# A depthwise convolution of 31 taps: one of its four channel blocks moved from VectorE to GpSimd

### What does this kernel compute?

```python
CONF_WIDTH = 31
D_CONF = 512
a, g = jnp.split(glu, 2, axis=-1)
u_conf = jnp.concatenate([conf_hist, a * jax.nn.sigmoid(g)], axis=1)
conv = _dwconv_valid(u_conf, w_dw_conf) + b_dw_conf
conf = jax.nn.silu(_layernorm(conv, ln_conf_g, ln_conf_b))
...
merged = g_a * (attn @ w_branch[0]) + g_b * (conf @ w_branch[1]) + g_c * (short @ w_branch[2])
```

### What does the change do?

In each layer, once GpSimd has formed the inputs of both convolutions, it does all 31 taps of block 3: the first as one instruction (product plus bias), each further one as a product into a small buffer of two rows (`tap_out`) and a sum into `conv`. Two semaphores order these. VectorE's list of taps loses block 3: blocks 0 and 1 go in pairs as before, then block 2 alone, each of its taps tied to the one before; the numbers of taps in the portions are the same. Before `conv_ready`, VectorE waits for GpSimd's last tap.

```diff
--- before.py
+++ after.py
@@ -259,6 +259,7 @@
         prob = mb("prob", [P, NKS])
         probT = mb("probT", [P, 2, 640])
         hT_hi = mb("hT_hi", [P, DC, T], F32R)
+        tap_out = mb("tap_out", [P, 2, UCW - CH])
         mixer.close()
 
 
@@ -468,6 +469,8 @@
         attn_copied = sem("attn_copied")
         short_ready = sem("short_ready")
         conv_ready = sem("conv_ready")
+        pool_taps = sem("pool_taps")
+        pool_mult = sem("pool_mult")
         ln_sum = sem("ln_sum")
         xc_ready = sem("xc_ready")
         ln_sq = sem("ln_sq")
@@ -848,6 +851,22 @@
 
                         pool.wait_ge(u_ready, 8 * l + 4 * (stage == "cxs") + j + 1)
                         nc.gpsimd.sem_inc(tmp_free, 1)
+                last_c = BC - 1
+                for w in range(CW):
+                    tap = dwc[:, l, w * BC + last_c:w * BC + last_c + 1]
+                    src = u_conf[:, last_c, w:w + UCW - CH]
+                    if w == 0:
+                        nc.gpsimd.tensor_scalar(conv[:, last_c, :], src, tap,
+                                                vec[:, l, R_BDW + last_c:R_BDW + last_c + 1], ALU.mult,
+                                                ALU.add).then_inc(pool_taps, 1)
+                        continue
+                    if w >= 3:
+                        pool.wait_ge(pool_taps, CW * l + w - 2)
+                    nc.gpsimd.tensor_scalar(tap_out[:, w % 2, :], src, tap, None, ALU.mult).then_inc(pool_mult, 1)
+                    pool.wait_ge(pool_mult, (CW - 1) * l + w)
+                    pool.wait_ge(pool_taps, CW * l + w)
+                    nc.gpsimd.tensor_tensor(conv[:, last_c, :], conv[:, last_c, :], tap_out[:, w % 2, :],
+                                            ALU.add).then_inc(pool_taps, 1)
 
 
             rows = (P, P, TS)
@@ -2125,7 +2144,7 @@
                     dve.sem_inc(short_ready, 1)
 
 
-                taps = [(w, c + h) for c in (0, 2) for w in range(CW) for h in range(2)]
+                taps = [(w, c) for w in range(CW) for c in range(2)] + [(w, 2) for w in range(CW)]
                 w_cv = UCW - CH
 
                 def conv_taps(count):
@@ -2140,7 +2159,7 @@
                                                   ALU.mult, ALU.add)
                         else:
                             ins = V.scalar_tensor_tensor(conv[:, c, :], src, tap, conv[:, c, :], ALU.mult, ALU.add)
-                        if c % 2:
+                        if c:
                             link(ins)
                     del taps[:count]
 
@@ -2224,6 +2243,7 @@
                 for j in range(4):
                     conv_taps(len(taps) if j == 3 else TAPS_SHORT)
                     if j == 3:
+                        dve.wait_ge(pool_taps, CW * (l + 1))
                         dve.sem_inc(conv_ready, 1)
                     merge("short", j, 2 * DC, True)
                 for j in range(4):
```

### What does the profiler show before the change?

The page is one execution under the profiler, slowest core; times in us unless marked ns, Lnnn a source line. Parts: engine busy times, 40 slices in busy tenths (PEclk is TensorE's granted clock), DMA queues, the critical chain, the costliest instruction groups (busy, mean ns, idle before and its releaser), DMA issues.

```text
span 1416.5 us, 25001 instructions
## 1 busy us (share of the span) xinstructions
PE 1368.0 (97%) x9581; PEld 1209.6 (85%) x9581; DVE 1013.2 (72%) x1405; ACT 784.0 (55%) x1077; POOL 41.2 (3%) x66
## 2 busy tenths in 40 slices
PE   6999999999999999999999999999899999999996
PEld 5889999877899999997999998777588888888884
DVE  1487999875554544335789988755698988898887
ACT  1544448734453333325443586345777787788764
POOL 0010100000000000000001000000100000000030
PEclk8999999999999999999999999999999999999999
DMA  9966743226637777546668662256999999999993
GB/s 328 243 188 206 251 141 120 75 75 196 201 109 223 224 232 228 180 134 187 172 209 293 188 189 79 90 164 206 255 326 384 381 382 385 377 386 385 377 382 125
DMA packets 282693, 328.43 MB, mean 232 GB/s; under 512 B 34654, under 2 KB 192806, under 8 KB 282598
## 3 DMA queue, kind: packets, MB, share of 16 engines
q1 hardware_dynamic: 276146, 317.18, 68.2%
q0 software_dynamic: 1472, 5.24, 1.4%
q10 hardware_dynamic: 4980, 4.69, 1.0%
HBM read 312.41 MB, written 14.66 MB: 231 GB/s over the span
## 4 chain that ended last, share of the span: by engine, by line
PE 87%; DVE 7%; ACT 2%; issue 2%; DMA 2%; SPq 0%; DVEq 0%; ACTq 0%
PE mmp L915 15%; PE mmp L917 14%; PE mmp L916 14%; PE mmp L1408 8%; PE mmp L1409 8%; PE mmp L1410 8%; PE mmp L909 6%; DVE conv L2142 2%; DMA ring<-in_w_ada_dram 2%; PE px L980 1%; PE lg L980 1%; PE px L1181 1%; DVE ring_lo L2285 1%; PE lg L1137 1%; PE lg L1162 1%
## 5 line engine op out<-in xcount | busy, mean ns | idle before, releaser
L915 PE MATMUL mmp<-hT_hi,wm_hi 128*128 128x320 f32 (+1 forms) x976 | 310.8, 318 | 3.4 <-issue 3.1
L917 PE MATMUL mmp<-hT_hi,ring_lo 128*128 128x320 f32 (+1 forms) x976 | 302.5, 310 | 0.0
L916 PE MATMUL mmp<-hT_lo,wm_hi 128*128 128x320 f32 (+1 forms) x848 | 261.7, 309 | 0.0
L2053 DVE TENSOR_TENSOR ring_lo<-ring,wm_hi 128x1024 fp32r<-128x1024 f32 (+1 forms) x124 | 148.3, 1201 | 66.2 <-ACT wm_hi L1620 63.8
L915 PEld LDWEIGHTS mmp<-hT_hi,wm_hi 128*128 128x128 f32 (+1 forms) x976 | 183.2, 188 | 7.8 <-issue 5.5
L917 PEld LDWEIGHTS mmp<-hT_hi,ring_lo 128*128 128x128 f32 (+1 forms) x976 | 183.4, 188 | 0.3
L1620 ACT CAST wm_hi<-ring 128x1024 fp32r<-128x1024 f32 (+1 forms) x124 | 126.8, 1031 | 79.9 <-PE mmp L917 72.3
L916 PEld LDWEIGHTS mmp<-hT_lo,wm_hi 128*128 128x128 f32 (+1 forms) x848 | 159.5, 188 | 0.2
L1577 ACT ACTIVATE tmp<-mmp 128x320 f32<-128x320 f32 x68 | 29.8, 438 | 199.9 <-PE mmp L917 148.8
L2285 DVE TENSOR_TENSOR more_lo<-more,we_hi_a 128x2048 fp32r<-128x2048 f32 (+2 forms) x64 | 128.0, 2020 | 15.2 <-ACT we_hi_a L1804 14.3
L2142 DVE SCALAR_TENSOR_TENSOR conv<-u_conf,dwc,conv 128x350 f32<-128x350 f32 x240 | 132.0, 581 | 3.1
(11 more groups left out here) (411 smaller groups left out, 2848.8 us busy)
## 6 DMA issues: line engine op xcount, KB each, us to landing
ring<-in_w_in_dram SPq DMA_DIRECT2D x104, 512.0 KB, 4.8
ring<-in_w_exp_in_dram SPq DMA_DIRECT2D x64, 512.0 KB, 8.1
more<-in_w_exp_in_dram SPq DMA_DIRECT2D x64, 512.0 KB, 10.4
ring<-in_w_ada_dram SPq DMA_DIRECT2D x52, 512.0 KB, 6.8
more<-in_w_exp_out_dram SPq DMA_DIRECT2D x48, 512.0 KB, 6.5
wide<-in_w_ada_dram SPq DMA_DIRECT2D x44, 512.0 KB, 7.3
ring<-in_w_ffn_in_dram SPq DMA_DIRECT2D x44, 512.0 KB, 5.4
ring<-in_w_branch_dram SPq DMA_DIRECT2D x48, 256.0 KB, 2.9
```

Source lines behind the costliest of these rows:

```text
L915: nc.tensor.matmul(out, w_hi, x_hi, start=is_first, stop=False)
L916: nc.tensor.matmul(out, w_hi, x_lo, start=False, stop=False)
L917: return nc.tensor.matmul(out, w_lo, x_hi, start=False, stop=is_last)
L2053: V.tensor_tensor(mix_rows(ring_lo, l, s, r), mix_rows(ring, l, s, r), mix_hi(l, s, r).bitcast(F32), ALU.subtract).then_inc(mix_lo_ready, 1)
```

### What were the times without the change?

| | |
|---|---|
| time, median of 3 | 1421.22 us (1420.38 to 1421.23) |
| the profiled execution's own time | 1418.28 us |
| its span in the profile | 1416.5 us |
| TensorE matmul busy | 1368.0 us (97%) |
| VectorE busy | 1013.2 us (72%) |
| ScalarE busy | 784.0 us (55%) |
| GpSimd busy | 41.2 us (3%) |
| VectorE, taps at L2142 | 240 instructions, 132.0 us, 581 ns each |

### Faster or slower?

The edit cost 1.6% of the run time.

The changed kernel took 1442.78 us (median of 4, 1440.79 to 1443.2) beside 1420.8 us for the kernel before: a ratio of 1.0158, 95% interval 1.0142 to 1.0174. It is slower by 22 us, outside the range of the prediction. The profiled execution has a span of 1439.0 us, 22.5 us more.

What follows compares the result with a forecast made beforehand. The prediction took TensorE to bound the kernel where the change acts. From 1421.2 us it took 1.0 for the ended wait and added 2.4 for VectorE's disturbance: about 1422.5 us, range 1419 to 1431 us.

Steps and rivals of the forecast that it cites:

- the 14 us taken from the end of VectorE's list: End of the convolution: 26 taps between the merges leave VectorE; TensorE's own work fills that time, only 0.48 us on path.
- the 1 us: Gain forecast from ending TensorE's wait of 0.48 us behind VectorE's last taps: -1 us in two layers.
- GpSimd needs 50 to 65 us a layer: GpSimd's taps at 1.6 to 2 us each, from 768 us to near 845, well before 910; waiting costs nothing.
- VectorE loses about 8 us a layer: Beside GpSimd's instructions VectorE slows; with some 20 us of GpSimd's time beside such instructions, about 8 us a layer.
- one overlapped group of score updates: Basis for VectorE's slowdown: beside a GpSimd product of 1.26 us, three score updates took 2.02 us instead of 1.48.
- only 20 us of overlap: Assumed GpSimd time lying beside VectorE instructions that it slows, giving VectorE's loss of about 8 us a layer.
- 5.2 us a layer of that vanish in VectorE's idle time: Gates stage: VectorE's 5.2 us idle set against its loss of about 8 us a layer, leaving 3 us.
- the lead of the low halves: Low halves of the weights: their lead partly hides the 3 us left of VectorE's loss.
- 1.2 us a layer reach TensorE: VectorE's loss after idle time and lead: 1.2 us a layer put on the path, +2.4 us in all.
- its strongest way to a slower end: GpSimd's taps meet VectorE's through gates and attention, softmax steps having little lead; most of 8 us a layer reaches TensorE, about 1434 us.

### Why was the prediction wrong?

The main cause of the measured 22 us is that GpSimd's taps slow VectorE's instructions in the very stretch in which VectorE has no time to spare and TensorE is a softmax step behind it. With VectorE's list untouched and GpSimd's taps merely added, the kernel took 1438.7 us against 1419.3; with GpSimd's products and sums cut from 350 to 8 columns and all else of the change kept, 1415.6 us. VectorE's busy time fell from 1012.1 to 982.4 us by that cut alone.

- **TensorE bounds the stretch, and the 14 us taken from the end of VectorE's list are worth only TensorE's wait of 0.5 us a layer.** Right in kind. That wait is gone, and in the last 18.5 us before the convolution's sums VectorE is busy 3.16 us while TensorE is still busy 18.10. There TensorE regains 0.75 us a layer, matched matmul by matmul with the kernel before. In size, the run with 8 columns gained 0.1 to 0.5%, a little more than the 1 us, and why is not known.
- **GpSimd needs 50 to 65 us a layer, ends well before the taps are needed, and the wait for it costs nothing.** The time was too small: products took 1603 ns and sums 1038 ns on average, 80 us a layer for 61 instructions. I had priced each instruction at 0.8 to 1.0 us; a sum takes 0.80 us at least, but a product 1.16 us. The wait indeed costs nothing: the taps end near 252 us, 70 us early.
- **VectorE loses about 8 us a layer.** This is the first step that failed. It lost 29.7 us in the two layers, 14.8 each: 1012.1 us busy against 982.4 with the narrow GpSimd instructions. By count times growth of the mean against the kernel before, these are the long convolution's taps 10.3, the low halves of the weights 9.0, the short convolution 5.4 and 2.1, scaling of probabilities 1.1, the short branch's product 1.0, the last top-k mask 0.7. I had taken one overlapped group of score updates as the measure and counted only 20 us of overlap, where GpSimd works for 80 us a layer, some 50 of them after the top-k rounds, beside mostly such instructions as it slows.
- **5.2 us a layer of that vanish in VectorE's idle time.** Right in kind: between GpSimd's first tap and the end of the softmax steps its idle time, waiting for the high halves of the weights from ScalarE, fell from 5.2 to 1.7 us in layer 0 and from 5.5 to 1.0 in layer 1, 4.0 each.
- **Of what is left, the lead of the low halves hides part, and 1.2 us a layer reach TensorE.** The second failed step, and the larger. 29.7 less 8.0 are 21.7 us, 10.8 a layer, and about as much reached TensorE: matched in the same way, it ran 11.8 us late at the end of layer 0's attention and 11.0 us more in layer 1. The low halves do have a lead, but TensorE never came to wait for them; it waited for probabilities and for the logits' buffer, 17.1 us instead of 0.4. These steps lie behind the same low halves and taps in VectorE's order, and between 210 and 250 us of layer 0 the scaled probabilities had been ready 0.1 to 3.0 us before TensorE took them. The prediction named just this as its strongest way to a slower end, but with 8 us a layer it came to 1434 us. Its own sum with the measured terms, 1421.2 - 1.0 + 21.7, gives 1441.9.
- **The clock was missing from the sum.** After a wait of 2.37 us the granted clock was 0.50 for 6 us, the 1.2 GHz level, and the matmuls started 0.267 us apart instead of 0.147. Over the run, the same 9581 matmuls took 5.1 us more. 16.7 us of new waits and 5.1 us of slower matmuls make 21.8 of the 22.5 us by which the span grew. The slower matmuls need not be a further cause, since VectorE's loss makes 21.7 us alone: TensorE may have spent at the low clock time in which it would else have waited for VectorE. What the clock costs by itself was not measured, and that the waits caused it is read from their order in the trace.

That place and not amount decides was shown by one pair of runs. With only 13 of GpSimd's 31 taps a layer, run beside VectorE's top-k rounds, the kernel took 1419.3 us, as before (ratio 0.9998, 0.9982 to 1.0014). With the same 13 begun some 27 us later, beside the short convolution, softmax steps and taps, it took 1435.6 us (1.0113, 1.0088 to 1.0138). VectorE lost 4.7 us in the first place and 18.6 in the second, both against the 982.4 us with narrow instructions. So the place sets first how much VectorE loses; what TensorE's nearness behind it adds was not tested apart from that.

The Trainium skill, page "SBUF — State Buffer", section "Who interferes with whom", states that VectorE contends with a GpSimd instruction that reads SBUF when it has two SBUF inputs itself, or runs in a two-port mode, as tensor_scalar can; that with one SBUF input outside those modes it does not; and that the one that starts first holds the port while the other blocks. The durations here agree on which instructions are slowed: the two-input low halves went from 1225 to 1300 ns on average and one that met a GpSimd sum took 1960, the tensor-scalar form of the short convolution from 382 to 643, while the top-k instruction stayed at 755 (757 before) and the logits' one, with an input in PSUM, at 683. That the later one blocks fully fits these lengths, but no run here shows it directly.

### What carries over to other kernels?

Before moving work to GpSimd, mark in the timeline what VectorE does while it would run: beside two-input or tensor-scalar instructions on SBUF, count what both lose; beside VectorE's top-k rounds, 13 taps a layer were free here. Then ask who waits for VectorE soonest after it, since VectorE's excess less its own idle time reached TensorE in full. Work freed behind a saturated engine (here 14 us a layer at the end) counts only by the wait that it ends.

### What did the runs show of the hardware?

- On GpSimd a tensor-scalar product of 350 fp32 columns took 1.16 us at least with one operation, and 0.56 us at least with a second one (add 0.0): 60 instructions each, medians 1432 and 784 ns. Why is open. The sum of two tensors took 0.80 us at least.
- Being shorter did not make GpSimd's products less of a burden on VectorE: VectorE's busy time was 1010.6 us with the short form and 1012.1 with the long one, against 982.4 with products and sums of 8 columns, and the kernel took 1.0176 and 1.0158 of its time before.
